# A hybrid conv/SSM block on eight cores: weight units of 4 MB loaded by one transfer over all partitions, two under way, in place of two transfers over even and odd partitions, three under way

## The chip, the cores and the metric

The kernel runs on all 8 cores of one Trainium2 chip, one program on every core. The metric is the device time of the slowest core, in microseconds. All data is float32.

## The reference

One layer over 256 positions of width 2048. Cut to what matters:

```python
h = rmsnorm(x, norm_mix_pre)
proj = h @ w_in                          # 2048 -> conv a, gate, z, xBC, dt
u = silu(layernorm(causal_conv31(a * sigmoid(gate))))
y = gated_rmsnorm(ssd_chunked(silu(causal_conv4(xBC)), dt) + D * xh, z)
x = x + rmsnorm(concat([u, y]) @ w_out, norm_mix_post)      # 2048 x 2048
h = rmsnorm(x, norm_ffn_pre)
f = (silu(h @ w_gate) * (h @ w_up)) @ w_down                # 2048 x 5632, twice, and 5632 x 2048
x = x + rmsnorm(f, norm_ffn_post)
```

## The kernel before

Each core computes 32 of the 256 positions. Up to the state-space part it works on a window of all positions up to its own, so that no core needs another's data. Every core reads all the weights, once, 199.60 MB in all.

The weights come as a stream of units (`stream`, line 247 on), in a fixed order that is written out by hand. First the mixing stage: 20 units of `STEP` = 4096 floats for each partition (2 MB), of w_glu, w_blocks, w_c and w_z. Then, "from w_out on", units of `WIDE` = 8192 floats (4 MB): 4 of w_out, 16 of w_ffn (gate and up of two passes of 512 columns for each of four tiles), 8 of w_ffn's third pass with 6144 floats (3 MB), 10 of w_down. At the end come 3 small units of w_last (1 MB) and 2 of w_end (half a MB). Directly ahead of w_out stands the last unit of w_blocks, and ahead of that the last of w_z.

All units go through `ring`, an area of 8 slots of `STEP` floats for each partition (allocated in line 118). A wide unit takes two neighbouring slots and begins at an even one. Each slot has a semaphore, `part_loaded`, which rises by 16 with each landing.

A wide unit is loaded by two transfers: the even partitions (`slice(0, P, 2)`), counted on the first slot's semaphore, and the odd ones (`slice(1, P, 2)`), counted on the second's. Each moves the full length of its 64 rows. A small unit is one transfer over all 128 partitions. The list `transfers` holds them in order.

SP issues them all, in the loop that ends at line 321. Ahead of transfer t it waits for the landing of transfer t - 3 (`FLIGHT` = 3), so that at most three are under way, and then on `multiplied`, which TensorE raises by one for each unit it has used, until the units whose slots this one overwrites are used (`must_be_free`, line 274).

TensorE uses the units in the same order. Its helper `unit` (line 751) waits for both halves of a wide unit and returns the part of the ring. The matmuls of w_out and w_down are in `row_product` (line 939), those of w_ffn at line 1007, both with the 32 positions as the stationary side in four column tiles. After the last w_end unit TensorE joins the sums of squares (line 948), ScalarE and VectorE finish the norm and the residual (lines 487, 493, 710, 747), and SP stores the 32 rows.

Of the kernel before, what the change touches and what calls it, by code (L numbers as in the profile page):

```python
# [24 lines left out]
P = 128  # L25
# [29 lines left out]
WIDE, STEP = 8192, 4096  # L55
UNIT = -1
SLOTS = 8
SQ_ACT = 1088
FLIGHT = 3
# [37 lines left out]
def build(nc, x_win, x_own, params, post, w_dt, w_glu, w_c, w_blocks, w_z, w_out, w_ffn, w_down, w_last, w_end, out):  # L97
    ctx = ExitStack()
    with ctx:
        place = {"at": -(-nc.sbuf_base // 64) * 64}  # L100

        def sb(name, shape, at=None):
            size = 4
            for n in shape[1:]:
                size *= n
            size = -(-size // 32) * 32
            here = place["at"] if at is None else at
            if at is None:
                place["at"] += size
            return nc.alloc_sbuf_tensor_at(name, shape, F32, offset=here), here + size  # L110

        def keep(name, shape):
            return sb(name, shape)[0]

        def sem(name):
            return ctx.enter_context(nc.semaphore(name))

        ring = keep("ring", [P, SLOTS * STEP])
# [5 lines left out]
        post_rows, _ = sb("post_rows", [TILES, 2, RW], e)  # L124
        seg_rhs, e = sb("seg_rhs", [P, WH, HEADS, OWN], e)
        gate_buf, _ = sb("gate_buf", [P, NB * BANK], e)
        sq_work, e = sb("sq_work", [P, RW], e)
        glu_row, _ = sb("glu_row", [P, NB * BANK], e)
# [6 lines left out]
        c_prod, _ = sb("c_prod", [P, GROUPS, OWN, TAPS4], rows_at)  # L135
# [35 lines left out]
        turn_by, _ = sb("turn_by", [P, WH, P], turn_at)  # L171
# [24 lines left out]
        part_loaded = [sem(f"part_loaded{i}") for i in range(SLOTS)]  # L196
# [50 lines left out]
        stream = [({"glu": w_glu, "c": w_c, "block": w_blocks, "z": w_z}[kind][n], STEP) for kind, n in MIX_ORDER]  # L247
# [3 lines left out]
        for w, (_, width), k in zip(w_ffn, PASSES, PASS_K):  # L251
            AT_FFN.append(len(stream))
            stream += [(w[n], k * 2 * TILES * width) for n in range(KC // k)]
# [3 lines left out]
        stream += [(w_end[half], D // 2) for half in range(2)]  # L257


        unit_slots, transfers, lap = [], [], [0] * SLOTS  # L260
        turn = 0
        for n, (src, size) in enumerate(stream):
            wide = size > STEP
            turn += turn % 2 if wide else 0
            parts = []
            for q in range(2 if wide else 1):
                slot = (turn + q) % SLOTS
                lap[slot] += 1
                parts.append((slot, 16 * lap[slot]))
                transfers.append((n, slice(q, P, 2) if wide else slice(0, P), *parts[-1]))  # L270
            unit_slots.append((turn, parts))
            turn += len(parts)

        def must_be_free(n):

            turn, parts = unit_slots[n]
            return max([m for m in range(n) if unit_slots[m][0] < turn + len(parts) - SLOTS], default=-1)

        SEG_BANKS = HEADS * OWN // BANK
        ACT_TURNS = (1, 4, 6)  # L280
# [27 lines left out]
        @block.sync  # L308
        def _(sp):
            for h in range(WH):  # L310
                sp.dma_start(x_rows[:, h, :], x_win[h * P:(h + 1) * P, :]).then_inc(x_loaded[h], 16)  # L311
            sp.dma_start(dt_cols[:, :, :], w_dt).then_inc(dtw_loaded, 16)
            for t, (n, rows, slot, landed) in enumerate(transfers):
                src, size = stream[n]
                at = unit_slots[n][0] % SLOTS * STEP
                if t >= FLIGHT:
                    _, _, earlier_slot, earlier_landed = transfers[t - FLIGHT]
                    sp.wait_ge(part_loaded[earlier_slot], earlier_landed)
                if must_be_free(n) >= 0:
                    sp.wait_ge(multiplied, must_be_free(n) + 1)  # L320
                sp.dma_start(ring[rows, at:at + size], src[rows, :]).then_inc(part_loaded[slot], 16)  # L321
            sp.wait_ge(out_made, 1)
            sp.dma_start(out, h_row[:, :]).then_inc(stored, 16)
            sp.wait_ge(stored, 16)
# [48 lines left out]
        def _(act):  # L373
# [109 lines left out]
            def row_squares(n, part, rows):  # L483

                sums, _, _ = row_stat(n)
                width = rows.shape[1]
                act.activation(sq_work[:, part * width:(part + 1) * width], rows, ACT.Square,  # L487
                               accum_out=sums[:, part:part + 1]).then_inc(sums_squared, 1)

            def row_root(n):  # L490
                _, rms, _ = row_stat(n)
                act.wait_ge(sums_joined, n + 1)
                act.activation(rms, ps[:, STAT_BANKS[n], n:n + 1], ACT.Sqrt, bias=eps, scale=1.0 / D).then_inc(rms_made, 1)
# [256 lines left out]
        def _(pe):  # L750
            def unit(n, q=0):

                turn, parts = unit_slots[n]
                if q == 0:
                    for slot, landed in parts:
                        pe.wait_ge(part_loaded[slot], landed)
                at, size = turn % SLOTS * STEP, stream[n][1]
                if size <= STEP:
                    return ring[:, at:at + size]
                return ring[:, at + q * size // 2:at + (q + 1) * size // 2]  # L760
# [38 lines left out]
            def glu_unit(n):  # L799

                w = unit(AT["glu", n]).rearrange("p (k g b j c) -> p k g b j c", k=GLU_K, g=2, b=NB, j=NT)
                for i in range(GLU_K):
                    k = GLU_K * n + i
                    for g in range(2):
                        for b in range(NB):
                            for j in range(NT):
                                last = pe.matmul(near_tile(NB * g + b, j), x_t[:, k, WIN - NEAR:WIN], w[:, i, g, b, j, :],  # L807
                                                 start=(k == 0), stop=(k == KC - 1))
                last.then_inc(multiplied, 1)

            def c_unit(n):

                w = unit(AT["c", n]).rearrange("p (k j c) -> p k j c", k=C_K, j=NT)
                for i in range(C_K):
                    k = C_K * n + i
                    for j in range(NT):
                        last = pe.matmul(near_tile(C_BANK, j)[:, 0:CW], x_t[:, k, WIN - NEAR:WIN], w[:, i, j, :],
                                         start=(k == 0), stop=(k == KC - 1))
                last.then_inc(multiplied, 1)

            def column_blocks(n):

                w = unit(AT["block", n]).rearrange("p (b k c) -> p b k c", b=2, k=KC)
                for b in range(2):
                    m = 2 * n + b
                    if m >= 2:
                        pe.wait_ge(x_in, m - 1)
                    for k in range(KC):
                        last = pe.matmul(ps[:, block_bank(m), 0:WIN], w[:, b, k, :], x_t[:, k, :], start=(k == 0), stop=(k == KC - 1))  # L829
                    last.then_inc(multiplied if b else first_block, 1)  # L830
                    if m == 0:
                        join_dt()
                    if m == BLOCKS - 2:
                        pe.wait_ge(ln_sq, 1)
                        ln_stat(u_sq, 256, ln_var)
# [278 lines left out]
```

## Time and profile before

| | us |
|---|---|
| median of 2 runs | 606.87 |
| lowest and highest | 606.3, 607.45 |
| the profiled execution | 607.62 |
| its span, slowest core (core 6) | 605.9 |
| spans of the other cores | 599.8 to 605.0 |

The time of an execution is that of its slowest core, and it includes 1.7 us that lie around the span from the first to the last instruction. A share of busy time is taken over the span. "SPq" is SP's queue of issued transfers; the time of such a row is that of the issue alone, and the landing is told apart. GB/s are those of one core.

### The profile page before, as it was taken

The numbers are of one execution on the slowest core, as the hardware profiler recorded it, in microseconds if no ns is written. First come the engines' busy times: TensorE is split into PE (matmuls) and PEld (weight loads), VectorE is DVE, ScalarE is ACT, GpSimd is POOL, SyncE is SP. The second block draws the span as 40 slices with busy tenths as digits, with TensorE's granted clock in tenths as the row PEclk, the third lists the DMA queues.
The fourth block names the chain that finished last, engine by engine and source line by source line (L and its number), as shares of the span: only waits on it lengthen the run. The fifth ranks groups of instructions, "written<-read, shape, count | busy, mean of one in ns | idle before, by whom it ended". The sixth has DMA issues, their size and how long they took to land.

```text
span 605.9 us, 5697 instructions; the slowest of 8 cores (599.8 to 605.9 us)
## 1 busy us (share of the span) xinstructions
PE 368.6 (61%) x2553; PEld 184.9 (31%) x2553; DVE 65.2 (11%) x124; ACT 53.6 (9%) x108; POOL 5.7 (1%) x26
## 2 busy tenths in 40 slices
PE   2999999999955543644355443556456444554356
PEld 2768667587521111111011011111111222322123
DVE  2241011476300100000000000000000000000001
ACT  3242011311410200000000000000000100000000
POOL 3000000000000000000000000000000000000000
PEclk9999999999976777676776777676776777676767
DMA  8999999999999999999999999999999999999994
GB/s 235 332 328 334 341 334 340 334 336 348 334 343 340 346 339 340 338 339 342 337 344 341 335 346 332 317 339 324 333 347 341 339 346 341 335 343 339 342 309 167
DMA packets 10431, 200.22 MB, mean 330 GB/s; under 512 B 1700, under 2 KB 1956, under 8 KB 2344
## 3 DMA queue, kind: packets, MB, share of 16 engines
q1 hardware_dynamic: 10256, 199.63, 97.6%
q10 hardware_dynamic: 152, 0.24, 0.3%
q8 instruction: 20, 0.33, 0.2%
q14 instruction: 3, 0.02, 0.0%
HBM read 199.60 MB, written 0.26 MB: 330 GB/s over the span
## 4 chain that ended last, share of the span: by engine, by line
DMA 98%; SPq 0%; PE 0%; issue 0%; DVE 0%; ACT 0%; DVEq 0%
DMA ring<-in_w_ffn 46%; DMA ring<-in_w_down 21%; DMA ring<-in_w_glu 13%; DMA ring<-in_w_out 6%; DMA ring<-in_w_c 3%; DMA ring<-in_w_z 3%; DMA ring<-in_w_blocks 3%; DMA ring<-in_w_last 2%; DMA ring<-in_w_end 1%; SPq L321 0%; SPq L311 0%; DVE h_row L747 0%; PE ps L939 0%; PE ps L948 0%; ACT sq_work L487 0%
## 5 line engine op out<-in xcount | busy, mean ns | idle before, releaser
L1007 PE MATMUL ps<-ring,h_t 128*32 128x512 f32 (+1 forms) x768 | 130.3, 846 | 135.1 <-DMA ring<-in_w_ffn 135.1
L1007 PEld LDWEIGHTS ps<-ring,h_t 128*32 128x32 f32 x768 | 35.8, 156 | 228.1 <-issue 226.2
L939 PE MATMUL ps<-ring,hid_t 128*32 128x256 f32 x704 | 63.4, 535 | 67.1 <-DMA ring<-in_w_down 65.6
L829 PE MATMUL ps<-x_t,ring 128*128 128x256 f32 x384 | 84.6, 380 | 0.0
L829 PEld LDWEIGHTS ps<-x_t,ring 128*128 128x128 f32 x384 | 72.6, 190 | 12.6 <-issue 2.9
L939 PEld LDWEIGHTS ps<-ring,hid_t 128*32 128x32 f32 x704 | 32.2, 152 | 97.8 <-issue 91.3
L736 DVE TENSOR_TENSOR hidden<-ps,silu_gate 128x512 f32<-128x512 f32 (+1 forms) x3 | 1.9, 647 | 264.5 <-PE ps L1007 264.5
L807 PE MATMUL ps<-ring,x_t 128*64 128x512 f32 x128 | 28.3, 595 | 0.0
L515 ACT ACTIVATE silu_gate<-ps 128x512 f32<-128x512 f32 (+1 forms) x3 | 1.7, 561 | 242.3 <-PE ps L1007 242.3
L939 PE MATMUL ps<-ring,y_t 128*32 128x512 f32 x64 | 11.5, 882 | 13.7 <-DMA ring<-in_w_out 13.7
L619 DVE SCALAR_TENSOR_TENSOR xs_t<-x_pad,par,xs_t 128x256 f32<-128x256 f32 x24 | 11.6, 484 | 45.8 <-ACT x_pad L418 45.2
L771 PE MATMUL ps<-turn_by,x_rows 128*128 128x128 f32 x64 | 8.8, 307 | 11.4 <-DVE turn_by L539 11.4
L743 DVE TENSOR_TENSOR scaled<-ps,post_g 128x256 f32<-128x256 f32 x2 | 0.8, 424 | 130.6 <-ACT sq_work L487 130.6
L807 PEld LDWEIGHTS ps<-ring,x_t 128*64 128x64 f32 x128 | 8.8, 137 | 17.3 <-issue 17.3
L487 ACT ACTIVATE sq_work<-ps 128x256 f32<-128x256 f32 (+1 forms) x3 | 1.4, 455 | 142.6 <-PE ps L939 142.6
L771 PEld LDWEIGHTS ps<-turn_by,x_rows 128*128 128x128 f32 x64 | 8.6, 223 | 11.4 <-issue 11.4
L592 DVE TENSOR_TENSOR taps_prod<-u_near,par 128x992 f32<-128x992 f32 x8 | 9.5, 1190 | 3.5 <-ACT u_near L444 3.3
L596 DVE TENSOR_REDUCE u<-taps_prod 128x32 f32<-128x992 f32 x8 | 9.5, 1186 | 0.3
L939 PEld LDWEIGHTS ps<-ring,y_t 128*32 128x32 f32 x64 | 2.9, 155 | 21.6 <-issue 21.6
L939 PE MATMUL ps<-ring,u 128*32 128x512 f32 x64 | 8.5, 668 | 0.0
L416 ACT ACTIVATE xs_t<-ps,par 128x256 f32<-128x256 f32 x8 | 4.5, 563 | 44.8 <-PE ps L829 44.8
L883 PE MATMUL ps<-ring,x_t 128*32 128x256 f32 x128 | 7.5, 381 | 0.0
(157 smaller groups left out, 142.1 us busy)
## 6 DMA issues: line engine op xcount, KB each, us to landing
ring<-in_w_ffn SPq DMA_DIRECT2D x32, 2048.0 KB, 18.5
ring<-in_w_down SPq DMA_DIRECT2D x20, 2048.0 KB, 18.3
ring<-in_w_ffn SPq DMA_DIRECT2D x16, 1536.0 KB, 14.3
ring<-in_w_glu SPq DMA_DIRECT2D x8, 2048.0 KB, 19.6
ring<-in_w_out SPq DMA_DIRECT2D x8, 2048.0 KB, 18.8
ring<-in_w_blocks SPq DMA_DIRECT2D x6, 2048.0 KB, 19.1
ring<-in_w_z SPq DMA_DIRECT2D x4, 2048.0 KB, 19.0
ring<-in_w_c SPq DMA_DIRECT2D x2, 2048.0 KB, 18.8
```

The costliest lines, as they stand in the source:

```text
L416: act.activation(dst, src, ACT.Identity, bias=pcol("xb", i), scale=pcol("xw", i * TAPS4 + TAPS4 - 1)).then_inc(x_first, 1)
L515: act.activation(silu_gate[:, i % 2, 0:width], ps[:, pass_banks(i)[0], 0:width], ACT.Silu).then_inc(gate_silu, 1)
L592: dve.tensor_tensor(taps_prod[:, :, :], windows(u_near[:, b, at:at + 1], [1, OWN], [1, TAPS]), pcol("dw_w", b * TAPS, TAPS).unsqueeze(1).t ...
L596: dve.tensor_reduce(u[:, b, :], taps_prod[:, :, :], AXIS_X, ALU.add).then_inc(conv_done, 1)
L619: dve.scalar_tensor_tensor(dst, x_pad[:, m % 2, k:k + WIN], pcol("xw", i * TAPS4 + k), dst, ALU.mult, ALU.add).then_inc(x_tap, 1)
L736: dve.tensor_tensor(hidden[:, i % 2, 0:width], ps[:, pass_banks(i)[1], 0:width], silu_gate[:, i % 2, 0:width], ALU.mult).then_inc(hid_made, 1)
L771: last = pe.matmul(ps[:, q, i * P:(i + 1) * P], x_rows[:, h, (k0 + i) * P:(k0 + i + 1) * P], turn_by[:, h, :], start=True, stop=True)
L807: last = pe.matmul(near_tile(NB * g + b, j), x_t[:, k, WIN - NEAR:WIN], w[:, i, g, b, j, :], start=(k == 0), stop=(k == KC - 1))
L829: last = pe.matmul(ps[:, block_bank(m), 0:WIN], w[:, b, k, :], x_t[:, k, :], start=(k == 0), stop=(k == KC - 1))
L883: last = pe.matmul(tile(Z_BANK, j)[:, 0:GPT * GW], x_t[:, k, WIN - OWN:WIN], w[:, i, j * GPT * GW:(j + 1) * GPT * GW], start=(k == 0), sto ...
L939: last = pe.matmul(tile(bank, j)[:, 0:width], chunk, w[:, i, j, b, :], start=(first and i == 0), stop=(final and i == len(chunks) - 1))
L1007: last = pe.matmul(tile(pass_banks(i)[g], j)[:, 0:width], h_t[:, k, :], w[:, g, j, :], start=(k == 0), stop=(k == KC - 1))
```

## The change

A wide unit is one transfer over all 128 partitions and is counted on the semaphore of its first slot alone. The list of transfers goes; SP walks over the units. What it waits for comes from `must_have_landed`: if this unit or the one ahead of it is wide, the unit two before this one, else the unit three before it. The wait on `multiplied` keeps its rule. TensorE waits for one semaphore for each unit.

```diff
-        unit_slots, transfers, lap = [], [], [0] * SLOTS
+        unit_slots, lap = [], [0] * SLOTS
         turn = 0
         for n, (src, size) in enumerate(stream):
             wide = size > STEP
             turn += turn % 2 if wide else 0
-            parts = []
-            for q in range(2 if wide else 1):
-                slot = (turn + q) % SLOTS
-                lap[slot] += 1
-                parts.append((slot, 16 * lap[slot]))
-                transfers.append((n, slice(q, P, 2) if wide else slice(0, P), *parts[-1]))
-            unit_slots.append((turn, parts))
-            turn += len(parts)
+            slot, taken = turn % SLOTS, 2 if wide else 1
+            lap[slot] += 1
+            unit_slots.append((turn, taken, 16 * lap[slot]))
+            turn += taken
 
         def must_be_free(n):
 
-            turn, parts = unit_slots[n]
-            return max([m for m in range(n) if unit_slots[m][0] < turn + len(parts) - SLOTS], default=-1)
+            turn, taken, _ = unit_slots[n]
+            return max([m for m in range(n) if unit_slots[m][0] < turn + taken - SLOTS], default=-1)
+
+        def must_have_landed(n):
+
+            return n - (FLIGHT - 1 if stream[n][1] > STEP or stream[n - 1][1] > STEP else FLIGHT)
...
-            for t, (n, rows, slot, landed) in enumerate(transfers):
-                src, size = stream[n]
-                at = unit_slots[n][0] % SLOTS * STEP
-                if t >= FLIGHT:
-                    _, _, earlier_slot, earlier_landed = transfers[t - FLIGHT]
-                    sp.wait_ge(part_loaded[earlier_slot], earlier_landed)
+            for n, (src, size) in enumerate(stream):
+                turn, _, _ = unit_slots[n]
+                if n >= FLIGHT:
+                    earlier, _, landed = unit_slots[must_have_landed(n)]
+                    sp.wait_ge(part_loaded[earlier % SLOTS], landed)
                 if must_be_free(n) >= 0:
                     sp.wait_ge(multiplied, must_be_free(n) + 1)
-                sp.dma_start(ring[rows, at:at + size], src[rows, :]).then_inc(part_loaded[slot], 16)
+                at = turn % SLOTS * STEP
+                sp.dma_start(ring[:, at:at + size], src).then_inc(part_loaded[turn % SLOTS], 16)
...
-                turn, parts = unit_slots[n]
+                turn, _, landed = unit_slots[n]
                 if q == 0:
-                    for slot, landed in parts:
-                        pe.wait_ge(part_loaded[slot], landed)
+                    pe.wait_ge(part_loaded[turn % SLOTS], landed)
```

On SP's queue, at the way from the mixing stage into w_out, this stands in a row before (the number of `part_loaded` is the slot whose landing is waited for; w_z takes slots 7, 0, 1 and 2, the last block unit slot 3):

```order
21 L321 DMA ring<-in_w_blocks 128x4096 [waits multiplied,part_loaded0]
22 L321 DMA ring<-in_w_out 64x8192 [waits multiplied,part_loaded1]
23 L321 DMA ring<-in_w_out 64x8192 [waits multiplied,part_loaded2]
24 L321 DMA ring<-in_w_out 64x8192 [waits multiplied,part_loaded3]
25 L321 DMA ring<-in_w_out 64x8192 [waits multiplied,part_loaded4]
26 L321 DMA ring<-in_w_out 64x8192 [waits multiplied,part_loaded5]
```

And this afterwards:

```order
21 L321 DMA ring<-in_w_blocks 128x4096 [waits multiplied,part_loaded0]
22 L321 DMA ring<-in_w_out 128x8192 [waits multiplied,part_loaded2]
23 L321 DMA ring<-in_w_out 128x8192 [waits multiplied,part_loaded3]
24 L321 DMA ring<-in_w_out 128x8192 [waits multiplied,part_loaded4]
25 L321 DMA ring<-in_w_out 128x8192 [waits multiplied,part_loaded6]
26 L321 DMA ring<-in_w_ffn 128x8192 [waits multiplied,part_loaded0]
```

The first unit of w_out waited with its first half for slot 1 (w_z's last unit but one) and with its second for slot 2 (w_z's last); now it waits as a whole for slot 2.

At the end of the stream, the last loads of w_down and what follows them, before:

```order
96 L321 DMA ring<-in_w_down 64x8192 [waits multiplied,part_loaded3]
97 L321 DMA ring<-in_w_down 64x8192 [waits multiplied,part_loaded4]
98 L321 DMA ring<-in_w_last 128x2048 [waits multiplied,part_loaded5]
99 L321 DMA ring<-in_w_last 128x2048 [waits multiplied,part_loaded6]
100 L321 DMA ring<-in_w_last 128x2048 [waits multiplied,part_loaded7]
101 L321 DMA ring<-in_w_end 128x1024 [waits multiplied,part_loaded0]
```

And afterwards:

```order
58 L321 DMA ring<-in_w_down 128x8192 [waits multiplied,part_loaded0]
59 L321 DMA ring<-in_w_down 128x8192 [waits multiplied,part_loaded2]
60 L321 DMA ring<-in_w_last 128x2048 [waits multiplied,part_loaded4] x2
61 L321 DMA ring<-in_w_last 128x2048 [waits multiplied,part_loaded6]
62 L321 DMA ring<-in_w_end 128x1024 [waits multiplied,part_loaded0]
63 L321 DMA ring<-in_w_end 128x1024 [waits multiplied,part_loaded1]
```

The second load of w_last waited for the first half of w_down's last unit (slot 6); now it waits for the unit before that one (slot 4), as the first load does.

## Rows read from the trace of the kernel before

**Rows 1.** The page's slices of the span: TensorE, DMA engines, bytes.

```profile
PE   2999999999955543644355443556456444554356
...
DMA  8999999999999999999999999999999999999994
GB/s 235 332 328 334 341 334 340 334 336 348 334 343 340 346 339 340 338 339 342 337 344 341 335 346 332 317 339 324 333 347 341 339 346 341 335 343 339 342 309 167
```

**Rows 2.** The page's DMA packets, and its queue of SP.

```profile
DMA packets 10431, 200.22 MB, mean 330 GB/s; under 512 B 1700, under 2 KB 1956, under 8 KB 2344
...
q1 hardware_dynamic: 10256, 199.63, 97.6%
```

**Rows 3.** The chain that ended last: engines, then three of its links (start, us).

```profile
DMA 98%; SPq 0%; PE 0%; issue 0%; DVE 0%; ACT 0%; DVEq 0%
...
142.16 18.50 DMA ring<-in_w_out
...
179.56 18.42 DMA ring<-in_w_ffn
197.98 0.02 issue
198.00 18.89 DMA ring<-in_w_ffn
```

**Rows 4.** What SP's queue waited for: us in total, times, longest us.

```profile
SPq L321 <- DMA ring<-in_w_ffn: 247.1, 48, 8.0
SPq L321 <- DMA ring<-in_w_down: 112.8, 20, 7.4
```

**Rows 5.** Timeline of TensorE in w_ffn's first passes: start, us, idle before.

```profile
253.65 5.16 PE L1007 MATMUL ps<-ring,h_t 128*32 128x512 f32 x32 [5.98 <-DMA ring<-in_w_ffn]
265.96 5.83 PE L1007 MATMUL ps<-ring,h_t 128*32 128x512 f32 x32 [7.15 <-DMA ring<-in_w_ffn]
278.77 6.24 PE L1007 MATMUL ps<-ring,h_t 128*32 128x512 f32 x32 [6.99 <-DMA ring<-in_w_ffn]
```

**Rows 6.** Windows by stage; cores 3 and 6; last columns granted clock, DMA share, GB/s.

```profile
core 3: us, PE busy (x) PEld busy (x) DVE busy (x) ACT busy (x) POOL busy (x), PEclk, DMA share, GB/s
...
180.00:380.00 200.00, 97.75 (x536) 25.95 (x540) 3.64 (x7) 4.41 (x9) 0.00 (x0) 0.70 1.00 342
...
core 6: us, PE busy (x) PEld busy (x) DVE busy (x) ACT busy (x) POOL busy (x), PEclk, DMA share, GB/s
20.00:140.00 120.00, 119.17 (x667) 82.41 (x669) 40.19 (x73) 26.04 (x52) 0.49 (x2) 1.00 1.00 336
...
180.00:380.00 200.00, 95.20 (x532) 25.04 (x528) 3.64 (x7) 4.41 (x9) 0.00 (x0) 0.71 1.00 339
385.00:455.00 70.00, 35.51 (x228) 11.55 (x228) 0.69 (x1) 1.19 (x2) 0.00 (x0) 0.71 0.99 334
456.00:582.00 126.00, 63.25 (x643) 30.66 (x643) 0.56 (x1) 2.47 (x4) 0.00 (x0) 0.71 1.00 340
```

**Rows 7.** Line 321's issues: ns min/median/max, first and last start.

```profile
L321 SPq DMA_DIRECT2D ring<-in_w_ffn x48: 471/472/473, 179.6 to 451.1; - x48
...
L321 SPq DMA_DIRECT2D ring<-in_w_z x4: 327/328/328, 97.5 to 116.6; - x4
```

**Rows 8.** The page's DMA issues: count, KB each, us to landing.

```profile
ring<-in_w_ffn SPq DMA_DIRECT2D x32, 2048.0 KB, 18.5
ring<-in_w_down SPq DMA_DIRECT2D x20, 2048.0 KB, 18.3
ring<-in_w_ffn SPq DMA_DIRECT2D x16, 1536.0 KB, 14.3
```

**Rows 9.** Timeline of SP's queue at the way into w_out: start, us.

```profile
123.29 0.33 SPq L321 DMA_DIRECT2D ring<-in_w_blocks  x1
129.35 6.62 SPq L321 DMA_DIRECT2D ring<-in_w_out  x2
```

**Rows 10.** Windows of the end, between SP's issues; core 6, then core 2.

```profile
575.50:583.30 7.80, 6.31 (x64) 3.26 (x64) 0.00 (x0) 0.00 (x0) 0.00 (x0) 0.65 0.97 323
583.30:589.20 5.90, 0.00 (x0) 0.00 (x0) 0.00 (x0) 0.00 (x0) 0.00 (x0) 0.60 0.91 310
589.20:591.70 2.50, 2.39 (x24) 1.35 (x28) 0.00 (x0) 0.00 (x0) 0.00 (x0) 0.50 0.80 243
...
589.20:591.70 2.50, 2.50 (x48) 1.46 (x43) 0.00 (x0) 0.00 (x0) 0.00 (x0) 0.90 0.99 374
```

## The prediction

> **What bounds the kernel now.** I read the page's slices first: the reader is to see that from the second slice to the last but one the 16 DMA engines are busy nine tenths or more, at 317 to 348 GB/s, while TensorE falls to 3 to 6 tenths once the mixing stage is over [rows 1]. The queue table says the same of the whole span: SP's queue holds the DMA engines 97.6% of it, and nearly all of the 200.22 MB come over it [rows 2]. The chain that ended last is 98% DMA, first instruction to last, and it is links of three transfers each, one waiting for the next [rows 3]. Then SP's own waits: what it waits for ahead of the w_ffn and w_down loads is a landing, 247.1 and 112.8 us in total, and TensorE's release of ring space is not in the list at all [rows 4]. So the wait on `multiplied` costs nothing today. TensorE has a unit done in 5 to 6 us and then idles 7 us for the next landing [rows 5]. The kernel is a stream of bytes at the rate that the loads get, with a short start and a short end. Only what changes that rate, lets a DMA engine run dry, or lengthens what stands behind the last landing can change the time.
>
> **The rate by stage.** On core 6 it is 336 GB/s in the mixing stage (units of 2048 KB, all 128 partitions), 339 in the first two passes of w_ffn (2048 KB parts), 334 in the third pass (1536 KB parts) and 340 in w_down; the DMA share is 0.99 to 1.00 throughout; the best such stretch of any core is core 3's 342 [rows 6]. So form and size move the rate by 1 to 1.5% here.
>
> **The change part by part.** It touches 38 units (4 of w_out, 16 and 8 of w_ffn, 10 of w_down), which are 76 transfers now and 38 then. The bytes and their order stay. They fill the span from 142 [rows 3] to 582 us, 440 us.
>
> 1. Issue time on SP. A 64-partition issue takes 472 ns, a 128-partition one of half the row 328 ns [rows 7]. The combined one is not in the trace. Bounds: 0.33 to 0.94 us (twice the present one); I take 0.6. SP waits 247.1/48 = 5.1 us ahead of each w_ffn issue [rows 4], so the issue is off the path unless the engines run dry while it goes on. Cost 0 while that cover stands; without it, at most 0.94 - 0.47, about 0.5 us for a unit. 38 issues less give nothing back, for the same reason.
>
> 2. What is under way when a transfer is issued. A 2048 KB part takes 18.5 us from issue to landing with three under way, hence 6.2 us each [rows 8]. Now, when a part's wait ends, two parts are left, 12.4 us of work. Afterwards, when a unit's wait ends (the unit two before it has landed), one unit of two parts is left: again 12.4 us, and 9.5 us in the third pass (two of 14.3/3 us), as now. The first half of a unit is issued at the moment it is now, the second half 6.2 us earlier. So the least cover is unchanged and the greatest grows from 18.5 to 24.8 us. Ring space: before and after, a unit needs the same older unit multiplied, the fourth back, and TensorE is done with a unit 5 to 6 us after its landing [rows 5]. The wait on `multiplied` of the second half comes 6.2 us earlier; behind it on SP stand only later loads. At that moment the second unit back has just landed, so the fourth back landed 25 us before; its 6 us of matmuls leave about 19 us. Cost 0.
>  The page "DMA: Bandwidth & Descriptors" (the Trainium skill, section "Anatomy of one DMA") gives each transfer a fixed 2.0 us beside its bytes; were that exposed, 38 transfers fewer would be worth about 76 us. Here a 2048 KB part takes 6.2 us and a 1536 KB one 14.3/3 = 4.8, where in proportion it would be 4.6: little of the fixed part is exposed, and rival D prices that little from rows [rows 8].
>
> 3. The third pass. Its rate is 334 against 339 and 340 around it, and its cover is the shortest, 9.5 us. If the engines that are ahead run dry a little at each refill, that is 70 us x (339/334 - 1) = 1.05 us, in 16 refills. Afterwards there are 8, each with the same cover. Bounds 0 to -1.05; I take half, -0.5 us.
>
> 4. The way into w_out. Here alone the cover gets shorter. Now the first half of w_out's first unit is issued at 129.35 us, with two 2048 KB units under way, the second at 129.35 + 6.62 - 0.47 = 135.5 [rows 7, 9]. Afterwards the whole unit waits for the last z unit, which is what the second half waits for now: it goes out at 135.5, with only the last block unit under way, 6.2 us of work. The nearest rows are of the end, where two 1024 KB loads are under way: 589.2 to 591.7 us, share 0.80 and 243 GB/s, a loss of 2.5 x (1 - 243/339) = 0.7 us; on core 2 the same stretch has 374 GB/s and no loss [rows 10]. Bounds 0 to 2.1 (three times the row, since the gap may be longer than this stretch). I take +0.7 us, once.
>
> 5. The way out of w_down. w_last's second transfer waits now for the first half of the last unit of w_down (583.3 us), afterwards for the unit before that one, so that it goes out with the first one at 575.5. Now 575.5 to 583.3 runs at 323 GB/s and 583.3 to 589.2 at 310: a loss of 7.8 x (1 - 323/339) = 0.37 and 5.9 x (1 - 310/339) = 0.50 us, together 0.9 [rows 10]. With a larger store behind them the leading engines can go on. From 589.2 on nothing changes: the same two loads are under way. Bounds 0 to -0.9; I take -0.4 us.
>
> 6. TensorE waits for one semaphore in place of two. The unit is whole at the same moment, so 0.
>
> 7. The rate of the merged form. The trace has no 128-partition load of 32 KB rows. The bounds are the stages: 336 (128 partitions, 16 KB rows) and 342 (the best core), against 339: 440 x (339/336 - 1) = +3.9 and 440 x (339/342 - 1) = -3.9 us. It is nearest to its own stage in bytes, row length and depth, so I take 0.
>  The page "HBM Reference" (the Trainium skill, section "Specifications (TRN2)") gives a core that shares its memory with a busy neighbour about 358 GB/s; at that rate the 440 us would be an estimated 417, 23 us less. No stretch in the stages here reaches it, the 128-partition ones least [rows 6].
>
> Sum: +0.7 - 0.5 - 0.4 = -0.2 us on the profiled execution's 607.62 (span 605.9 and 1.7 around it), 607.4. That execution lies 0.75 above the median of the runs shown, 606.87, so against the median I forecast **606.7 us**. That is no change: a measurement tells about 2% from none here, 12.1 us.
>
> **The rivals.**
> A, slower. The engines do not run in step, and one refill in 12.4 us in place of two lets the leading ones run dry at each. Place: the wait of SP on the landing of the unit two before. Price: the stretch 583.3 to 589.2 is a refill that came late and cost 0.50 us; at 37 refills that is +18.5, 625 us. It crosses 2% at 12.1/37 = 0.33 us each. For it: the third pass, with the shorter cover, is 1.5% slower, and the end runs dry. Against it: the least cover is the same 12.4 us, and with that the share is 1.00 for 200 us on end [rows 6]. Chance 0.04.
> B, a little slower: the merged form gets the mixing stage's rate, +3.9 us, 610.6. For it: that stage is the only one of 128-partition loads. Against: it also has TensorE, VectorE and small loads at work beside it. Chance 0.15.
> C, a little faster: the deeper store lifts the rate to the best stretch seen, -3.9 us, 602.8. For it: the shorter cover of the third pass costs rate, so a longer one might give some. Against: the share is already 1.00. Chance 0.14.
> D, faster by more: each transfer costs a little beside its bytes, and half as many cost half. From the rates [rows 6]: a 1536 KB part at 334 GB/s takes 4.71 us, a 2048 KB part at 339 takes 6.19, three quarters of which are 4.64; the 0.07 between is a quarter of the fixed cost, 0.27 us for each transfer. 38 fewer are -10.3 us, 596.4. Against it: the mixing stage has 2048 KB transfers too and is at 336, and in the third pass the shorter cover explains the same 1.5% (term 3), which the change doesn't lengthen. Chance 0.06, a sixth of it beyond 2%.
> E, faster by more, in another way: the odd and even rows share paths in memory or on the way to it, and whole blocks don't. The rate can be bounded only by the best slice, 348 GB/s [rows 1]: 440 x (339/348 - 1) = -11.4, 595.5. Against it: the 2048 KB units of the mixing stage are whole blocks already, at 336. Chance 0.02.
> That the change does not do what it says can be left out: the loads stand in the program as written, half as many at twice the partitions.
>
> **How the numbers follow.** The forecast has 0.59, A 0.04, B 0.15, C 0.14, D 0.06, E 0.02. With the bounds of terms 3 to 5 (-1.95 to +2.1) around B the top is 612; around C the bottom would be 600.9, and I put it at 600.5 to take in a little of D. A, E and most of D are left out. Faster by over 2%: 0.01 from D and 0.01 for what I have not thought of; slower: 0.04 from A; within 2%: the rest, 0.94.
>
> **What would show it.** Step 1: issues of 0.5 to 0.9 us, SP still waiting for landings alone. Step 2: a w_ffn unit takes about 24.8 us from issue to landing, the DMA share stays at 1.00 from 180 to 380 us, and `multiplied` stays out of SP's waits. Step 3: the third pass above 334 GB/s. Step 4: a dip in share or rate once, between 136 and 146 us. Step 5: above 323 GB/s from 575 to 583 us. Step 7: 338 to 341 GB/s in the w_ffn and w_down stages. Wrong would be a share below 0.98 in those stages, with dips about 12.4 us apart (A), a rate of 336 with a share of 1.00 (B), one of 342 and more (C, D, E), or a wait of SP for a matmul.

## The result, and the profile after

The changed kernel takes 612.59 us (median of 11 runs), the one before 606.75 (median of 10). The ratio is 1.0086, with a 95% interval of 1.0060 to 1.0112: 5.2 us slower. It leaves out one of the eleven runs, 621.87 us, in which one die was in a slower state, and so it is less than the 5.8 us between the medians. The change is within 2%, as forecast, but the median lies 0.6 us above the range of 600.5 to 612.0, and the forecast of 606.7 was for no change.

The profiled execution of the changed kernel took 609.23 us, 3.4 less than its median, and the one before 607.62, 0.9 more than its own. So these two traces show only 1.6 us of the 5.2, and the experiments have to carry the rest.

The page's slices look as before [rows 1]: the DMA engines are busy nine tenths and more.

```profile
DMA  8999999999999999999999999999999999999995
GB/s 236 329 325 340 336 339 338 334 342 332 338 318 339 343 331 332 337 340 334 341 342 334 343 327 343 333 338 341 335 334 344 336 343 342 334 336 340 341 314 178
```

The queue and the issues of the page, and the issues of line 321 (ns min/median/max, first and last start), answer [rows 2, 7, 8]:

```profile
DMA packets 9823, 200.22 MB, mean 330 GB/s; under 512 B 1092, under 2 KB 1348, under 8 KB 1736
...
q1 hardware_dynamic: 9648, 199.63, 97.7%
...
ring<-in_w_ffn SPq DMA_DIRECT2D x16, 4096.0 KB, 24.9
ring<-in_w_down SPq DMA_DIRECT2D x10, 4096.0 KB, 24.8
ring<-in_w_ffn SPq DMA_DIRECT2D x8, 3072.0 KB, 18.7
```

```profile
L321 SPq DMA_DIRECT2D ring<-in_w_ffn x24: 327/328/332, 178.8 to 447.1; - x24
```

The reader is to see that the merged transfer is as cheap to issue as any 128-partition one, 328 ns, and that a unit lands 24.9 us after its issue, with two under way. That is 12.45 us for a unit, where two halves took 2 x 18.5/3 = 12.3 before [rows 8]: about 1% more.

Where the bytes go slower is seen by stages. These are the windows of the slowest core, core 3 (last columns granted clock, DMA share, GB/s), to be read beside [rows 6]:

```profile
20.00:140.00 120.00, 119.17 (x664) 82.62 (x664) 39.84 (x72) 26.44 (x53) 0.49 (x2) 1.00 1.01 337
142.00:180.00 38.00, 30.62 (x254) 19.18 (x246) 10.54 (x24) 10.32 (x18) 0.00 (x0) 0.89 1.00 329
180.00:280.00 100.00, 46.47 (x264) 11.17 (x260) 2.95 (x6) 3.22 (x7) 0.00 (x0) 0.72 1.00 335
280.00:380.00 100.00, 46.10 (x264) 10.44 (x260) 0.69 (x1) 1.19 (x2) 0.00 (x0) 0.70 1.00 338
385.00:455.00 70.00, 33.48 (x232) 9.59 (x228) 0.69 (x1) 1.19 (x2) 0.00 (x0) 0.76 0.99 336
456.00:582.00 126.00, 61.20 (x623) 26.35 (x627) 0.56 (x1) 2.47 (x4) 0.00 (x0) 0.68 1.00 340
```

Of before, core 6, two of these windows:

```profile
142.00:180.00 38.00, 29.42 (x242) 18.62 (x238) 10.15 (x24) 10.32 (x18) 0.00 (x0) 0.89 1.01 341
180.00:280.00 100.00, 48.65 (x272) 13.10 (x268) 2.95 (x6) 3.21 (x7) 0.00 (x0) 0.70 1.00 340
```

The means of the eight cores say the same, in GB/s, before and then after: 338.4 and 329.5 in w_out (142 to 180 us), 340.2 and 336.4 from 180 to 280, 340.8 and 339.4 from 280 to 380, 336.5 and 339.8 in the third pass, 339.8 and 340.1 in w_down. From the rates alone, w_out loses 38 x (338.4/329.5 - 1) = 1.0 us, the next 100 us 1.1 us and the 100 behind them 0.4; the third pass gives 70 x (339.8/336.5 - 1) = 0.7 back. The DMA share stays at 1.00 where the rate is low: by this view the DMA engines do not idle, their transfers take longer.

SP's waits, to be read beside [rows 4], have a new kind of row behind those on landings:

```profile
SPq L321 <- DMA ring<-in_w_ffn: 264.3, 24, 13.1
SPq L321 <- DMA ring<-in_w_down: 120.7, 10, 12.7
...
SPq L319 <- PE ps L828: 6.6, 2, 5.4
```

The row of 6.6 us is a wait for ring space, for matmuls of the mixing stage (line 828). It did not hold anything up: the longest, 5.4 us, came behind SP's issue of 153.1 us and was followed by 6.9 us of waiting for a landing.

At the end, the windows between SP's issues on core 3, to be read beside [rows 10]:

```profile
565.70:578.00 12.30, 6.38 (x64) 2.82 (x64) 0.00 (x0) 0.00 (x0) 0.00 (x0) 0.64 1.00 344
578.00:591.00 13.00, 5.31 (x64) 2.73 (x64) 0.00 (x0) 0.00 (x0) 0.00 (x0) 0.76 0.94 313
591.00:593.50 2.50, 2.42 (x24) 1.18 (x28) 0.00 (x0) 0.00 (x0) 0.00 (x0) 0.50 0.87 265
```

### The profile page after: what moved, and what is told of

It reads as the page before. It is cut to its first block, busy times and chain, and to the rows that moved or that the text cites. A ratio compares the mean times of both kernels' runs of the same rounds, so it can differ in the third digit from the quotient of the medians.

```text
span 607.5 us, 5589 instructions; the slowest of 8 cores (601.9 to 607.5 us)
## 1 busy us (share of the span) xinstructions
PE 364.1 (60%) x2553; PEld 175.4 (29%) x2553; DVE 65.4 (11%) x124; ACT 53.6 (9%) x108; POOL 6.1 (1%) x26
## 4 chain that ended last, share of the span: by engine, by line
DMA 99%; SPq 0%; PE 0%; issue 0%; DVE 0%; ACT 0%; DVEq 0%
DMA ring<-in_w_ffn 46%; DMA ring<-in_w_down 20%; DMA ring<-in_w_blocks 12%; DMA ring<-in_w_out 7%; DMA ring<-in_w_z 6%; DMA ring<-in_w_c 3%; DMA ring<-in_w_last 3%; DMA ring<-in_w_end 1%; SPq L311 0%; DVE h_row L747 0%; PE ps L938 0%; ACT sq_work L487 0%; SPq L312 0%; PE ps L947 0%; SPq L321 0%
## 5 line engine op out<-in xcount | busy, mean ns | idle before, releaser
L1006 PE MATMUL ps<-ring,h_t 128*32 128x512 f32 (+1 forms) x768 | 128.3, 835 | 137.8 <-DMA ring<-in_w_ffn 137.8
L1006 PEld LDWEIGHTS ps<-ring,h_t 128*32 128x32 f32 x768 | 30.9, 155 | 233.6 <-DMA ring<-in_w_ffn 151.4
L938 PEld LDWEIGHTS ps<-ring,hid_t 128*32 128x32 f32 x704 | 28.2, 149 | 103.4 <-DMA ring<-in_w_down 57.3
## 6 DMA issues: line engine op xcount, KB each, us to landing
ring<-in_w_ffn SPq DMA_DIRECT2D x16, 4096.0 KB, 24.9
```

What stands on the lines that cost most here:

```text
L938: last = pe.matmul(tile(bank, j)[:, 0:width], chunk, w[:, i, j, b, :], start=(first and i == 0), stop=(final and i == len(chunks) - 1))
L1006: last = pe.matmul(tile(pass_banks(i)[g], j)[:, 0:width], h_t[:, k, :], w[:, g, j, :], start=(k == 0), stop=(k == KC - 1))
```

## The experiments

Two theories stood at the start. By the first, the way into w_out costs: for once, 2 MB are under way instead of 4 when SP issues. By the second, the form or depth of the transfers costs in every unit. All ratios are to the kernel before on the same chip, with their 95% intervals.

**e1: the changed kernel, its first w_out unit one landing earlier.**

```diff
-            return n - (FLIGHT - 1 if stream[n][1] > STEP or stream[n - 1][1] > STEP else FLIGHT)
+            return n - (FLIGHT - 1 if n != AT_OUT and (stream[n][1] > STEP or stream[n - 1][1] > STEP) else FLIGHT)
```

> The changed kernel, but the first unit of w_out waits for the unit three before it, so that it goes out 6.2 us earlier, with two 2 MB units under way. Entry theory (the way into w_out, with 6.2 us of work under way once, is what costs: the rate falls to about 330 GB/s at 142 to 180 us and recovers slowly): the time comes back to within 1.5 us of before (ratio 0.998 to 1.003), and the window from 142 to 180 us is at 337 GB/s or more. Form or depth theory (4 MB over all partitions, or 8 MB under way, runs at a lower rate): stays at a ratio of 1.007 to 1.010.

Measured: 1.0056 (1.0037 to 1.0076). In the window from 142 to 180 us the rate is back:

```profile
142.00:180.00 38.00, 30.59 (x270) 18.86 (x262) 11.16 (x25) 10.32 (x18) 0.00 (x0) 0.92 1.01 338
```

But most of the time lost stays. The entry is not the whole of it.

**e2: the kernel before, with the changed kernel's late entry.**

```diff
-                    _, _, earlier_slot, earlier_landed = transfers[t - FLIGHT]
+                    _, _, earlier_slot, earlier_landed = transfers[t - (2 if t == AT_OUT else FLIGHT)]
```

> The kernel before, with even and odd partitions, but the first half of w_out's first unit waits for the last z unit, as in the changed kernel: the short cover once, all else as before. Entry theory: a ratio of 1.005 to 1.010, and 330 GB/s or so from 142 to 180 us. Form or depth theory: a ratio within 0.2% of 1.

Measured: 1.0024 (1.0010 to 1.0037), about 1.5 us. The core shown has

```profile
142.00:180.00 38.00, 28.01 (x245) 18.03 (x234) 10.52 (x24) 10.32 (x18) 0.00 (x0) 0.94 1.00 329
180.00:280.00 100.00, 48.36 (x268) 13.12 (x271) 2.95 (x6) 3.21 (x7) 0.00 (x0) 0.69 1.00 342
```

and, close behind the late issue, which comes at 137.70 us on this core (the DMA share is the last column but one):

```profile
137.00:139.00 2.00, 2.00 (x33) 1.53 (x36) 1.96 (x3) 0.90 (x2) 0.00 (x0) 1.00 0.52 221
```

Here DMA engines do run dry: 2 x (1 - 221/339) = 0.7 us are lost on the slowest core; the mean share of the eight cores in these 2 us is 0.86. The late entry alone lowers the rate of w_out and costs time, less than the theory wanted. With halves the rate is back from 180 us on.

**e3: halves, but both issued when the unit two before has landed.**

```diff
-                if t >= FLIGHT:
-                    _, _, earlier_slot, earlier_landed = transfers[t - FLIGHT]
-                    sp.wait_ge(part_loaded[earlier_slot], earlier_landed)
+                if n >= FLIGHT:
+                    for earlier_slot, earlier_landed in unit_slots[must_have_landed(n)][1]:
+                        sp.wait_ge(part_loaded[earlier_slot], earlier_landed)
```

> Even and odd partitions in two transfers, both issued when the unit two before has landed: the waits and the depth of the changed kernel with the form of the one before. Entry theory and depth theory: as the changed kernel, 1.007 to 1.010. Form theory (the 128-partition transfer of 32 KB rows is slower): within 0.2% of 1.

Measured: 1.0026 (1.0011 to 1.0041), as e2, which differs only in having no pairs. So the refill by 4 MB and the 8 MB under way cost nothing in time that can be told (rival A and the depth theory fall), and neither theory as stated holds alone: the entry has about a quarter of a per cent, and what is left is for the form.

**e4: the waits of before, halves by columns over all partitions.**

```diff
-                transfers.append((n, slice(q, P, 2) if wide else slice(0, P), *parts[-1]))
+                transfers.append((n, slice(q * size // 2, (q + 1) * size // 2) if wide else slice(0, size), *parts[-1]))
...
-                sp.dma_start(ring[rows, at:at + size], src[rows, :]).then_inc(part_loaded[slot], 16)
+                sp.dma_start(ring[:, at + cols.start:at + cols.stop], src[:, cols]).then_inc(part_loaded[slot], 16)
```

> The waits and the depth of the kernel before, three halves under way, but the halves are the left and the right half of the columns over all 128 partitions (rows of 16 KB). Entry theory and depth theory: within 0.2% of 1. Form theory (all partitions at once, in place of every second one): 1.005 or more.

Measured: 1.0072 (1.0051 to 1.0094). This agrees with the form theory by its number, but the place is another. The loss is in the third pass alone, where the pieces of a row are 12 KB, 24 KB apart; the other stages are as before:

```profile
280.00:380.00 100.00, 46.88 (x268) 12.20 (x264) 0.69 (x1) 1.19 (x2) 0.00 (x0) 0.71 1.00 340
385.00:455.00 70.00, 34.97 (x228) 11.41 (x228) 0.69 (x1) 1.19 (x2) 0.00 (x0) 0.71 0.98 322
```

All partitions in one transfer is thus not what costs in the first two passes. What a transfer reads may be: here each one still skips every second piece of 16 KB.

**e5: even and odd partitions as before, but each half packed in HBM.** The launch lays the 64 rows of a half behind one another; the transfer reads them as one block.

```diff
-                sp.dma_start(ring[rows, at:at + size], src[rows, :]).then_inc(part_loaded[slot], 16)
+                sp.dma_start(ring[rows, at:at + size], src[rows.start * P // 2:(rows.start + 1) * P // 2, :] if size > STEP else src).then_inc(part_loaded[slot], 16)
...
+        shared[n] = v.reshape(len(v), P // 2, 2, -1).transpose(0, 2, 1, 3).reshape(v.shape)
```

> The kernel before, even and odd partitions in two transfers, three under way, but in HBM the 64 rows of a half lie behind one another, where before every second row was skipped. Source theory (the form costs because of the addresses that the DMA engines read in step): slower, 1.005 to 1.008. Destination theory (it costs because of the partitions that they write in step): within 0.2% of 1.

Measured: 1.0048 (1.0028 to 1.0069). The partitions written, the waits and the depth are those of before; only the addresses read differ. So the source has a part in it. The trace, though, does not show where the time goes: its rates are close to those of before in every stage (means of the cores 338.8 in w_out, 340.6 and 339.2 in the two passes, 338.1 in the third, 339.8 in w_down), and the slowest core has

```profile
180.00:280.00 100.00, 46.63 (x268) 12.48 (x264) 2.96 (x6) 3.22 (x7) 0.00 (x0) 0.74 1.00 338
```

The reading rests on the time alone.

**e6: whole units that read every second row.** Two units are laid into one another in HBM, row by row; else as e1.

```diff
-        stream += [(w_out[n], WIDE) for n in range(OUT_UNITS)]
+        stream += [(w_out[n // 2, :, n % 2, :], WIDE) for n in range(OUT_UNITS)]
...
+        shared[n] = v.reshape(len(v) // 2, 2, P, -1).transpose(0, 2, 1, 3)
```

> Whole units over all 128 partitions, two under way, the first of w_out issued early (as in e1_early_entry), but in HBM two units are laid row by row into one another, so that a transfer reads every second row of 32 KB, as the halves do. Source theory: back to within 0.2% of 1. Destination theory: 1.004 to 1.008, as e1_early_entry's 1.0056.

Measured: 1.0032 (1.0013 to 1.0050), between the two expectations, and its interval overlaps with e1's. Inconclusive by itself.

**e7: halves of the lower and the upper 64 partitions.**

```diff
-                transfers.append((n, slice(q, P, 2) if wide else slice(0, P), *parts[-1]))
+                transfers.append((n, slice(q * P // 2, (q + 1) * P // 2) if wide else slice(0, P), *parts[-1]))
```

> The kernel before, but the halves are partitions 0 to 63 and 64 to 127, so that both the rows read and the partitions written are neighbours. Source and destination theory both: slower, 1.004 or more. A theory that only the number of partitions in a transfer (64 or 128) counts: within 0.2% of 1.

Measured: 1.4503 (1.4458 to 1.4549), 877.65 us. No theory here had that size. One of its windows:

```profile
180.00:280.00 100.00, 30.52 (x170) 8.52 (x170) 3.89 (x9) 4.14 (x9) 0.00 (x0) 0.64 1.01 212
```

212 GB/s with a full DMA share. This is a limit on the written side, since e5 reads blocks of 64 packed rows too, and not one of 64 partitions, since it writes 64 alternate ones, at 338.

**e8: the kernel before with four halves under way.**

```diff
-FLIGHT = 3
+FLIGHT = 4
```

> The kernel before with FLIGHT 4 in place of 3: four transfers of 2 MB under way from the start. Cover theory (the short cover is what costs, at the way into w_out and in the third pass): 0.1 to 0.5% faster, the third pass above 337 GB/s. Depth theory (8 MB under way are too many): 1.003 or more.

Measured: 1.0003 (0.9985 to 1.0021). The third pass has 339.8 GB/s as a mean of the cores in place of 336.5, yet no time comes of it that can be told. Depth neither harms nor helps.

**e9: e1 with each row of the wide units padded by 4 KB in HBM.**

```diff
+    for n in ("w_out", "w_down", *[f"w_ffn{i}" for i in range(len(w_ffn))]):
+        shared[n] = np.pad(shared[n], ((0, 0), (0, 0), (0, 1024)))
...
-                sp.dma_start(ring[:, at:at + size], src).then_inc(part_loaded[turn % SLOTS], 16)
+                sp.dma_start(ring[:, at:at + size], src[:, 0:size]).then_inc(part_loaded[turn % SLOTS], 16)
```

> As e1_early_entry (whole units over all partitions, two under way, early entry), but each weight row of the wide units is padded by 4 KB in HBM, so that the rows lie 36 KB apart. Source theory in the form of aligned addresses (engines that read 32 KB rows in step meet at the same places of the memory): back to 1.000 or below. Source theory in the form of packed blocks, or destination theory: 1.003 to 1.007 as e1_early_entry.

Measured: 1.0011 (0.9992 to 1.0029). Whole units over all partitions, two under way, without a loss that can be told on this chip.

**e10 and e11: the kernel before with the same padding, and with that of the mixing stage too.** The edit is that of e9, with `src[rows, 0:size]`; e11 adds w_glu, w_c, w_blocks and w_z to the names.

> The kernel before with the same padding of 4 KB behind each row of the wide units; the halves read rows 72 KB apart. Aligned addresses: 0.2 to 1% faster than before. Otherwise within 0.2% of 1.

> As e10, and the rows of the mixing stage padded by 4 KB too (16 KB rows 20 KB apart). Aligned addresses: faster than e10, with the mixing stage at 339 GB/s or more in place of 336.6. Otherwise as e10.

Measured: 0.9996 (0.9980 to 1.0013) and 1.0011 (0.9992 to 1.0030); the mixing stage stays at 335.8 GB/s as a mean of the cores. The halves have nothing to gain from padding, and the mixing stage is not slow for this reason.

**e12: the changed kernel, late entry and all, with e9's padding.** It has e9's edit on the changed kernel.

> The changed kernel as it is, with its late entry into w_out, but with the rows of the wide units padded by 4 KB in HBM. If the two causes add up: the padding takes away about 0.45%, the entry's 0.25 to 0.3% stays, a ratio of 1.002 to 1.005, with 326 to 333 GB/s from 142 to 180 us. If the entry's cost comes only together with the packed rows: within 0.2% of 1. If the padding's gain was chance: 1.007 or more.

Measured: 1.0018 (0.9991 to 1.0044), on a chip where the kernel before takes 601.13 us. The mean rate in w_out is 334.9 GB/s against 342.9 in the next window, so the dip of the entry is there. The interval allows the sum of the two causes, and it also allows no loss. It ends below the 1.007 expected had the padding's gain been chance.

**e13: e9 with 256 B of padding, and e14: e9 with three whole units under way.**

```diff
-        shared[n] = np.pad(shared[n], ((0, 0), (0, 0), (0, 1024)))
+        shared[n] = np.pad(shared[n], ((0, 0), (0, 0), (0, 64)))
```

```diff
-            return n - (FLIGHT - 1 if n != AT_OUT and (stream[n][1] > STEP or stream[n - 1][1] > STEP) else FLIGHT)
+            return n - FLIGHT
```

> As e9_whole_padded_rows (whole units, early entry), but padded by 256 B in place of 4 KB. Alignment to some KB counts: the loss of e1_early_entry stays, 1.004 to 1.007. Any break of the packing or of the power of two is enough: 0.999 to 1.003, as with 4 KB.

> As e9_whole_padded_rows, but three whole units under way (12 MB). More cover helps: 0.997 to 1.000. Depth harms: 1.003 or more. Neither: 1.001, as e9.

Measured: 1.0035 (1.0022 to 1.0047) and 1.0028 (1.0015 to 1.0041). Whether a small padding leaves part of the loss is not settled: the interval of e13 touches that of e9 and that of e1, and on its own chip 4 KB of padding stands at 1.0018 (e12) and 1.0028 (e14), no clear step away. More work under way does not help; whether it harms can't be told, since the interval of e14 overlaps with that of e9.

**e15, e16, e17: the changed kernel, e1 and e9 side by side on one chip.** Until here e1 and e9 had run on different chips.

> The changed kernel itself, beside the next two on one chip. 1.006 to 1.011.

> e1_early_entry again, on the same chip as e15 and e17. If the entry costs 0.2 to 0.3%: 0.002 to 0.003 below e15. If packed rows cost half a per cent: 1.004 to 1.007.

> e9_whole_padded_rows again, on the same chip. If packed rows are what costs: 0.003 to 0.006 below e16. If the difference between e1 and e9 was one between chips: within 0.001 of e16.

Measured: 1.0085 (1.0061 to 1.0110), 1.0073 (1.0050 to 1.0097) and 1.0020 (1.0005 to 1.0036). The first repeats the result. The step from e15 to e16 is smaller than either interval, and the one from e16 to e17, which only pads the rows, is 0.5%, with intervals that do not meet. The interval of e17 leaves out 1, so the padding takes most of the loss, not all. One window of each, on the slowest core, first e16, then e17:

```profile
180.00:280.00 100.00, 44.74 (x264) 11.07 (x260) 2.95 (x6) 3.22 (x7) 0.00 (x0) 0.70 1.00 335
```

```profile
180.00:280.00 100.00, 49.19 (x268) 12.08 (x272) 2.95 (x6) 3.21 (x7) 0.00 (x0) 0.69 1.00 338
```

The share is 1.00 in both: with packed rows the same engines are as busy and deliver less. As means of the eight cores it is 336.1 against 339.6 GB/s here, and 337.6 against 339.5 in w_down.

**What the slowest core hides.** The time is that of the slowest of eight cores. Taken instead as the mean of the eight spans, over the same runs as the ratios, e15 is 3.6 us longer than the kernel before on its chip, e16 3.4 and e17 1.1; on the other chips e1 is 2.7 longer, e5 1.6, e6 1.5, e3 0.9, e9 0.8 and e2 0.5. By this measure the padding takes back 2.3 of 3.4 us. Packed rows under halves (e5) cost about half of what the merged form costs, and every second row under the merged form (e6) gives back less than half of e1's loss. The late entry costs 0.5 us (e2) or 0.2 (e15 less e16); the rest of its 1.5 us is that the slowest core stands further behind the mean. So it is with the change itself: in e15 the slowest core is 3.5 us behind the mean, in the kernel before 2.3.

No version was faster than the kernel before by more than its interval.

## Why the prediction was wrong

The step that failed is step 7, the rate of the merged form. It set the bounds at +3.9 to -3.9 us and then took 0, because the merged form was "nearest to its own stage in bytes, row length and depth". It measured +0.56% and +0.73% (e1, e16), 3.4 and 4.4 us, one just inside the upper bound and one above it. That is rival B's size, which had a chance of 0.15. B's ground was the number of partitions in a transfer. The runs point to another: e4 moves all partitions at the rate of before in the first two passes, e5 loses 0.48% with 64 alternate partitions once the rows it reads are packed, and the padding of 4 KB takes most of the loss of the merged form away (e16 to e17, 1.0073 to 1.0020). In the halves, each transfer skips every second row, and this skipping was a property of the old form that had value. It is not shown to be the whole: e6 gave it to the merged form and kept 1.0032. I had counted partitions, bytes and row length, and not the addresses.

Steps 1 and 2 held in what they cost, and nothing speaks against step 6, which no run takes by itself. The issue takes 328 ns, at the lower bound of step 1 and below the 600 that I took. A unit lands 24.9 us after its issue; in e3 the refill by whole units and the greater depth cost nothing that can be told. `multiplied` does appear in SP's waits, which step 2 said it would not: it counted with the matmuls of w_ffn, and at the way into w_out the ring space still hangs on those of the mixing stage. The waits lie under those on a landing and cost nothing.

Step 4 named the right place and was mis-sized: +0.7 us taken, 1.5 measured in e2 (0.6 to 2.2 by its interval), inside its bounds. Of its mechanism a part is shown: in e2 engines run dry behind the late issue, 0.7 us on the slowest core. In the changed kernel there is little of it, and what was not expected is larger: the share stays at 1.00 in w_out while the rate is low, 317.5 GB/s from 142 to 155 us, then 333.6 and 337.9 to 168 and 180 us, as means of the eight cores (before: 335.1, 336.0 and 344.5). Why the rate stays low behind a late issue is open.

Step 3 had its sign right in the trace: the third pass is at 339.8 GB/s in place of 336.5, 0.7 us where 0.5 was taken. Whether time comes of it is open: e8 has the same rate there and no gain, and e1 and e16 have 337.6 and 337.0.

Step 5, a gain of 0.4 us, is not shown. The second w_last load went out early, at 578 us, but 13 us at 313 GB/s behind it lose 13 x (1 - 313/339) = 1.0 us on core 3, as much as the 0.9 before on core 6. From the first w_last issue to the end of the span the mean of the eight cores is 29.4 us before, 28.9 in the changed kernel and 29.4 in e15.

So the sum, -0.2, should have been about +3.4 to +4.4 for step 7 and +1.5 for step 4, with little given back: 5 to 6 us, where 5.2 were measured. The range itself was added up wrongly at its top: B's 610.6 with the +2.1 of the small terms is 612.7, not 612, while the bottom, 602.8 - 1.95, is right. B with the entry's cost alone comes to 606.87 + 3.9 + 1.5 = 612.3. One reading beside step 7 was also wrong, that the 128-partition stretches have the lowest rate: they are at 336, the third pass with its 64-partition parts at 334 [rows 6].

Rival A, a loss at each refill, is refuted by e3 (1.0026, all of it the entry's as far as can be told). Rival C (a deeper store) has e8's 1.0003 and e14's 1.0028 against it. D and E were gains of 10 and 11 us, from half as many transfers and from whole blocks. The slower result could have hidden a gain, but e9 does not: with the rows padded, half as many transfers give 1.0011 and the halves 0.9996 (e10), on one chip. And reading whole blocks cost time (e5): E had the direction of the address effect the wrong way round. The fixed 2.0 us that the prediction takes from the Trainium skill's page "DMA: Bandwidth & Descriptors" is given there for transfers issued by GpSimd; those here are issued by SP.

What stays open is the mechanism of the packed rows. The Trainium skill's page "DMA: Bandwidth & Descriptors" (section "Latency and other measured facts") reports copies between HBM tensors that fall to half rate where the rows of a tile lie 4 MB apart, restored by 4 KB of padding on each row and not by 192 B. Its pitches start at 512 KB, ours is 32 KB, and the loss here is 0.5%. The 4 KB work here too (1.0073 to 1.0020); 256 B gave 1.0035, on another chip. But e6, with a pitch of 64 KB, also a power of two, was no slower than e1, so the pitch alone does not explain it. The padding also moves the start of every unit, which no run takes apart from the pitch; e5 leaves the starts where they were. No run here shows which engine reads which row.

## What to carry to other kernels

When a stream of weights is bound by the DMA engines' rate, "the same bytes in fewer transfers" need not be neutral: write down for each form which addresses are read and which partitions are written at the same time, and put a chance on each of them, before taking the rate of the old form for the new one. Here the layout in HBM (4 KB behind each row, 0.5%) did more than the number of transfers and the depth, which did nothing that can be told; try it before them. And at a change of unit size in a stream, look at what is under way at the first larger load: one late issue cost here 0.24% (e2), more than all the refills behind it (e3).

## What the runs showed of the hardware

- Halves of 64 neighbouring partitions load at 208 to 212 GB/s on the slowest core, those of 64 alternate ones at 334 to 341 (e7 against before). The page "SBUF — State Buffer" (the Trainium skill, section "Door 1: The DMA port swizzle (why `[64,N]` ≈ `[32,N]`)") has partitions 0 to 63 on eight of the 16 ports that DMA writes through; half of its 435 GB/s is an estimated 218, and the trace's 212 agrees.
- Pieces of 12 KB, 24 KB apart, loaded at 322 GB/s, pieces of 16 KB, 32 KB apart, at 340 (e4). No run shows why.
- A DMA share of 1.00 does not say that the rate is the highest to be had: 329, 335 and 342 GB/s all stood beside it, and 210 in e7.
- A 128-partition issue takes SP 328 ns whether its rows are 16 or 32 KB long, one of 64 alternate partitions 472 ns.
